# Odd attention, units 8 to 15: output operand of units 0 to 7 filled at unit 8, its products from unit 10 on, last heads in two banks

**Profiler page.** The page is one execution under the profiler, slowest core; times in us unless marked ns, Lnnn a source line. Parts: engine busy times, 40 slices in busy tenths (PEclk is TensorE's granted clock), DMA queues, the critical chain, the costliest instruction groups (busy, mean ns, idle before and its releaser), DMA issues.

```text
span 1457.9 us, 18564 instructions
## 1 busy us (share of the span) xinstructions
PE 1414.0 (97%) x6613; PEld 1163.2 (80%) x6613; DVE 1154.8 (79%) x1150; ACT 987.8 (68%) x966; POOL 51.5 (4%) x71
## 2 busy tenths in 40 slices
PE   7989999999988899999999999999999999999997
PEld 6866888887766788888888888888888888888885
DVE  4684555547586798888888888889888888888997
ACT  5564643435564677787787787787778778777775
POOL 1010100000110100000000000000000000000200
PEclk9999999999999799999999999999999999999999
DMA  9422875635343399999999999999999999999993
GB/s 334 146 88 65 300 250 180 198 119 195 125 144 118 122 391 387 384 386 387 383 372 388 386 366 388 386 369 386 387 370 380 387 382 375 388 386 360 388 387 146
DMA packets 218111, 440.15 MB, mean 302 GB/s; under 512 B 7358, under 2 KB 11504, under 8 KB 218064
## 3 DMA queue, kind: packets, MB, share of 16 engines
q1 hardware_dynamic: 213424, 424.21, 80.7%
q0 software_dynamic: 3472, 11.27, 2.2%
q10 hardware_dynamic: 1168, 4.07, 0.7%
HBM read 426.93 MB, written 12.59 MB: 301 GB/s over the span
## 4 chain that ended last, share of the span: by engine, by line
PE 90%; DVE 5%; issue 2%; ACT 2%; DMA 0%; DVEq 0%; ACTq 0%
PE bank L1656 28%; PE bank L1661 28%; PE bank L1657 28%; PE bank L2245 2%; PE bank L1840 1%; PE bank L1901 1%; PE bank L2200 0%; DMA x_sb<-in_x_dram 0%; DVE w_lo L976 0%; PE bank L2208 0%; DVE key_mask L1169 0%; PE bank L1917 0%; DVE w_lo L998 0%; ACT w_hi L446 0%; PE bank L1695 0%
## 5 line engine op out<-in xcount | busy, mean ns | idle before, releaser
L998 DVE TENSOR_TENSOR w_lo<-raw,w_hi 128x2048 fp32r<-128x2048 f32 x336 | 762.7, 2289 | 102.9 <-ACT w_hi L476 102.3
L476 ACT ACTIVATE w_hi<-raw 128x2048 fp32r<-128x2048 f32 x336 | 643.4, 1919 | 159.7 <-PE bank L1661 159.6
L1656 PE MATMUL bank<-w_hi,xg_hi 128*128 128x512 f32 x896 | 354.7, 396 | 0.9 <-DVE xg_lo L1496 0.9
L1657 PE MATMUL bank<-w_hi,xg_lo 128*128 128x512 f32 x896 | 350.0, 391 | 0.0
L1661 PE MATMUL bank<-w_lo,xg_hi 128*128 128x512 f32 x896 | 240.0, 390 | 0.1
L1656 PE MATMUL bank<-w_hi,ht_hi 128*128 128x512 f32 x528 | 207.5, 393 | 3.2 <-issue 2.5
L1657 PE MATMUL bank<-w_hi,ht_lo 128*128 128x512 f32 x528 | 206.3, 391 | 0.0
L1661 PEld LDWEIGHTS bank<-w_lo,xg_hi 128*128 128x128 f32 x896 | 168.2, 188 | 35.9 <-DVE w_lo L998 0.5
L1656 PEld LDWEIGHTS bank<-w_hi,xg_hi 128*128 128x128 f32 x896 | 168.9, 188 | 35.0 <-issue 1.1
L1657 PEld LDWEIGHTS bank<-w_hi,xg_lo 128*128 128x128 f32 x896 | 169.0, 189 | 33.8
L1656 PE MATMUL bank<-w_hi,xt_hi 128*128 128x512 f32 (+3 forms) x384 | 149.6, 394 | 3.6 <-ACT w_hi L446 3.4
(11 more groups left out here) (317 smaller groups left out, 1073.6 us busy)
## 6 DMA issues: line engine op xcount, KB each, us to landing
raw<-in_od_w_gate_e_dram SPq DMA_DIRECT2D x112, 1024.0 KB, 8.1
raw<-in_od_w_up_e_dram SPq DMA_DIRECT2D x112, 1024.0 KB, 8.7
raw<-in_od_w_down_e_dram SPq DMA_DIRECT2D x112, 1024.0 KB, 8.5
raw<-in_od_w_qkv_dram SPq DMA_DIRECT2D x12, 1024.0 KB, 5.3
raw<-in_ev_w_gate_dram SPq DMA_DIRECT2D x11, 1024.0 KB, 5.2
raw<-in_ev_w_up_dram SPq DMA_DIRECT2D x11, 1024.0 KB, 5.2
raw<-in_ev_w_down_dram SPq DMA_DIRECT2D x11, 1024.0 KB, 5.1
raw<-in_ev_w_in_dram SPq DMA_DIRECT2D x6, 1024.0 KB, 12.5
```

Of the source, the lines that this page charges most:

```text
L476: act.activation(w_hi[:, g % HL, :], raw[:, g % RAW, :], ACT.Copy).then_inc(hi_ready, 1)
L998: dve.tensor_tensor(w_lo[:, g % HL, :], raw[:, g % RAW, :], w_hi[:, g % HL, :].bitcast(F32), ALU.subtract)\
L1656: pe.matmul(out_ap, l_hi, r_hi, start=first, stop=False)
L1657: pe.matmul(out_ap, l_lo, r_hi, start=False, stop=False)
```

**Old kernel.**

| | before |
|---|---|
| median of 3 runs | 1460.18 us (1458.34 to 1462.4) |
| profiled execution, its own time | 1459.77 us |
| its span in the profile | 1457.9 us |
| PE busy | 1414.0 us, 97% |
| DVE busy | 1154.8 us, 79% |
| ACT busy | 987.8 us, 68% |
| chain that ended last: PE | 90% |
| idle of PE before the expert products of the hi tiles (L1656, w_hi by xg_hi, 896 products) | 0.9 us |

**Reference program.**

```python
def diff_mixer(h, w_qkv, lambda_q1, lambda_k1, lambda_q2, lambda_k2, g_sub, w_out, layer):
    q, k, v = jnp.split(h @ w_qkv, 3, axis=-1)
    ...
    def block(q0):
        s = jnp.einsum('bqhcd,bkhcd->bhcqk', q_slice(q, q0), k, preferred_element_type=jnp.float32) * scale
        s = jnp.where(chunk_visible(q0, S), s, NEG_INF)
        p = jax.nn.softmax(s, axis=-1)
        a = (p[:, :, 0] - lam * p[:, :, 1]).astype(v.dtype)
        return jnp.einsum('bhqk,bkhd->bqhd', a, v)
    o = sweep_query_blocks(block, S)
    o = rms_norm(o, g_sub) * (1.0 - lambda_init)
    return o.reshape(B, S, MIX_ODD) @ w_out
```

**Modification.** On TensorE, the transpositions of the operand of units 0 to 3 (`fill_o(1, 0, 0)`) move from step 2 of units 8 to 15 to a place ahead of its scores, those of units 4 to 7 from step 5 to step 2. The pieces of the output projection start at step 2 and not at 4, and 10 of the 12 run in the loop where 9 did; the transpositions for units 8 to 11 move into step 10. The last two heads' value products of units 14 and 15 go to bank 5. VectorE copies a finished bank ahead of the work beside the step and not behind it, and takes its sums of squares at later steps in pairs. The split of T_OUT1 on VectorE goes into steps 0 and 1. The normalization of units 8 to 11 moves from step 9 to 8. ScalarE calls an exponential of one column ahead of the loop, right behind the square root.

```diff
@@ ScalarE
             turn(18, 2, lambda g: turn_c(1, 0, g))
+            hi_part(T_OUT1)
             root(HEAD_MS, 8)
+            act.activation(stat[:, 95:96], ones[:, 0:1], ACT.Exp)
             turn(20, 2, lambda g: turn_c(1, 1, g))
-            hi_part(T_OUT1)
+            fill_o(1, 0, 0)
             def beside_second(i):
                 if i == 1:
                     qkv_unit(5)
                 elif i == 3:
-                    fill_o(1, 0, 0)
-                elif i == 6:
                     fill_o(1, 0, 1)
-                hi_halves(i, [(T_OUT1 + 1, 1), (T_OUT1 + 2, 4)])
+                elif i == 8:
+                    root(HEAD_MS + 8, 4)
+                hi_halves(i, [(T_OUT1 + 1, 0), (T_OUT1 + 2, 3), (T_OUT1 + 3, 9)])
             attend_odd(1, beside_second)
-            root(HEAD_MS + 8, 4)
+            hi_halves(10, [(T_OUT1 + 3, 9)])
             fill_o(1, 1, 0)
             root(HEAD_MS + 12, 4)
-            hi_part(T_OUT1 + 3)
@@ VectorE, attend_odd
+                    if i == 6:
+                        dve.wait_ge(pv, u - 2)
+                        o = z[:, 0, 512 * half:512 * half + 512]
+                        dve.tensor_copy(o, B[7][:, :]).then_inc(o_out, 1)
+                    if i in (7, 8):
+                        dve.wait_ge(o_out, 4 + 2 * half + 1)
+                        head_squares(2 * half, 2 * (i - 7))
                     beside(i)
-                    if i in (6, 10):
-                        ...
+                    if half == 1 and i == 9:
+                        dve.wait_ge(pv, u - 3)
+                        link(dve.tensor_copy(z[:, 1, 512:768], B[7][:, 0:256]))
+                        head_squares(3, 0)
+                    if i == 10:
                         dve.wait_ge(pv, u - 2)
+                        if half == 0:
+                            dve.tensor_copy(z[:, 1, 0:512], B[7][:, :]).then_inc(o_out, 1)
+                            dve.wait_ge(o_out, 6)
+                            head_squares(1, 0)
+                        else:
+                            dve.tensor_copy(z[:, 1, 768:1024], B[5][:, 0:256]).then_inc(o_out, 1)
+                            dve.wait_ge(o_out, 8)
+                        head_squares(2 * half + 1, 2)
@@ VectorE, around units 8 to 15
+            dve.wait_ge(rows_cleared, 16 * (COLS + 1))
+            head_variance(0, 2)
             head_norm(0, 2)
             turn(20, 2, lambda g: turn_c(1, 1, g))
-            lo_part(T_OUT1)
-            dve.wait_ge(rows_cleared, 16 * (COLS + 1))
+            fill_o(1, 0, 0)
             def beside_second(i):
                 if i == 1:
                     qkv_unit(5)
                 elif i == 4:
-                    fill_o(1, 0, 0)
-                elif i == 7:
                     fill_o(1, 0, 1)
-                lo_halves(i, [(T_OUT1 + 1, 3), (T_OUT1 + 2, 6)])
-                if i == 9:
+                lo_halves(i, [(T_OUT1, 0), (T_OUT1 + 1, 2), (T_OUT1 + 2, 5)])
+                if i == 8:
+                    head_variance(2, 1)
                     head_norm(2, 1)
             attend_odd(1, beside_second)
+            head_variance(3, 1)
             fill_o(1, 1, 0)
             head_norm(3, 1)
@@ TensorE
+                        dst, col = B[7], 2 * DH * (h % 4)
+                        if half == 1 and i >= 9:
+                            pe.wait_ge(masked, 6 * H)
+                            dst, col = B[5], 2 * DH * (h % 2)
                         ...
             turn_heads(20, 1, 1)
+            pe.wait_ge(unit_out[15], 2)
+            fill_o(1, 0, 0)
             some_of(ahead, 2)
             ...
                 if i < 2:
                     some_of(ahead, 2)
                 elif i == 2:
-                    pe.wait_ge(unit_out[15], 2)
-                    fill_o(1, 0, 0)
                     pe.wait_ge(unit_out[16], 2)
-                elif i == 5:
                     fill_o(1, 0, 1)
-                if i >= 4:
-                    some_of(ahead_out, (2, 1, 2, 1, 1, 1, 1)[i - 4])
+                if i >= 2:
+                    some_of(ahead_out, (1, 2, 1, 1, 2, 1, 1, 1, 0)[i - 2])
+                if i == 10:
+                    fill_o(1, 1, 0)
             attend_odd(1, beside_second)
-            some_of(ahead_out, 2)
-            fill_o(1, 1, 0)
             all_of(ahead_out)
```

More of the change, by code:

```diff
@@ L1353, in attend_odd @@
                                                  pr[:, v % 3, 0:nk], ALU.mult, ALU.add).then_inc(mixed, 1)
-                    beside(i)
-                    if i in (6, 10):
-                        g = 2 * half + (i - 6) // 4
-                        dve.wait_ge(pv, u - 2)
[L1358 to L1365, removed]
@@ L1367, in head_norm @@
-            def head_norm(g0, n):
+                    if i == 6:
[5 more added lines that the diff above has]
+                        head_squares(2 * half, 2 * (i - 7))
+                    beside(i)
+                    if half == 1 and i == 9:
+                        dve.wait_ge(pv, u - 3)
+                        link(dve.tensor_copy(z[:, 1, 512:768], B[7][:, 0:256]))
+                        head_squares(3, 0)
@@ new lines, in head_squares, with head_variance @@
+            def head_squares(g, h0):
+                for h in (h0, h0 + 1):
+                    part = z[:, g % 2, 512 * (g // 2) + 2 * DH * h:512 * (g // 2) + 2 * DH * h + 2 * DH]
+                    one = dve.tensor_tensor_reduce(z[:, g % 2, D + 2 * DH * h:D + 2 * DH * h + 2 * DH], part, part, 1.0 / (2 * DH), 0.0,
+                                                   ALU.mult, ALU.add, stat[:, HEAD_MS + 4 * g + h:HEAD_MS + 4 * g + h + 1])
+                link(one)
+            def head_variance(g0, n):
@@ L1372, in head_norm @@
                 dve.tensor_tensor(mean, mean, recip[:, 0:4 * n], ALU.add).then_inc(var_ready, 1)
+            def head_norm(g0, n):
+                mean = stat[:, HEAD_MS + 4 * g0:HEAD_MS + 4 * (g0 + n)]
                 counts["root"] += 1
@@ L2105, in attend_odd @@
                             pe.wait_ge(o_out, 4 + 2 * half + b)
+                        dst, col = B[7], 2 * DH * (h % 4)
+                        if half == 1 and i >= 9:
+                            pe.wait_ge(masked, 6 * H)
+                            dst, col = B[5], 2 * DH * (h % 2)
                         for k in range(b + 1):
-                            m = pe.matmul(B[7][:, 2 * DH * (h % 4):2 * DH * (h % 4) + 2 * DH], pt[:, v % 2, k, :],
+                            m = pe.matmul(dst[:, col:col + 2 * DH], pt[:, v % 2, k, :],
                                           z[:, k, 2 * D + 2 * DH * h:2 * D + 2 * DH * h + 2 * DH], start=(k == 0), stop=(k == b))
```

**Forecast.** TensorE was taken to set the end. Its 5.6 us idle in units 8 to 15 plus 2 us for the clock made 7.6 us, of which about 60%, 4.6 us, was expected back: 1455.6 us, range 1451.5 to 1460.

**After the run.** The kernel needs nearly the same time, 0.47% less.

| | before | after |
|---|---|---|
| median of 11 runs each | 1460.18 us (1458.34 to 1464.35) | 1453.08 us (1450.36 to 1456.5) |
| ratio after to before | | 0.9953, 95% interval 0.9943 to 0.9963 |
| profiled execution, its own time | 1459.77 us | 1454.61 us |
| its span in the profile | 1457.9 us | 1452.8 us |
| PE busy | 1414.0 us | 1413.5 us |

The account below looks back on a forecast made before the run.

Parts of the forecast that it names:

- TensorE was not kept busy in units 8 to 15: From 430 to 460 us the unit's own chain does not fill TensorE, leaving 3.53 + 0.19 + 1.86 = 5.6 us idle.
- The wait of 1.56 us for the operand's first low part: TensorE's wait in units 8 to 15, forecast to go because the operand is filled earlier.
- about 60% of 7.6 us comes back, 4.6 us: Units 8 to 15: of 5.6 us idle plus 2 us for the clock, about 60% was expected to be saved.
- the clock was put at 2 us: Granted clock 0.76 and 0.90 from 430 to 450 us costs 3.4 us, partly counted as idle; 2 us taken.
- taking VectorE's 2.29 us split off the way to the first mask helps: Start of units 8 to 15: the change takes this split off VectorE's way; no separate size given.
- the harm that the prediction had feared of VectorE's order: Splits and squares delay masks, gaps move to later steps, low clock returns longer: 1463 us; slower by over 0.3%: 0.07.
- the earlier square root and transpositions take the first of two waits and leave the second: Units 8 to 11's operand: 1.28 us table load a step earlier, transposition inside the loop; of 2.3 us waits, 1.6 stays.
- what is saved reaches the end: The experts wait on TensorE's own products, with 0.9 us idle before theirs, so the saving arrives at the kernel's end.

**Why the prediction was right in its direction and short in its size.**

**The main cause.** The change made the kernel 0.47% faster, 1460.18 to 1453.08 us, because the normed output of units 0 to 7 is ready as an operand before unit 8 begins, and TensorE then has useful pieces of the output projection in steps 2 and 3 of units 8 to 15, where it had none and so came to steps 3 and 4 before the units' own chain and the operand were ready. With that part alone put back (operand filled at steps 2 and 5, pieces from step 4, the split of T_OUT1 ahead) the kernel took 1457.93 us, 4.9 us more than with the change, and units 8 to 15 took 22.32 us from first to last scores, against 18.54 us with the change and 22.40 us before it. With only the pieces put back to step 4 the time was 1455.21 us and the stretch from unit 8's scores to the experts was 4.3 us longer in the trace, so by the trace the earlier pieces are more than half of the gain; the 2.1 us between the medians are not clear of noise.

**That TensorE was not kept busy in units 8 to 15, and that this set the end there: right.** From unit 8's scores to the first product with the operand of units 8 to 11, its idle time went from 6.8 to 2.6 us, and the stage from 36.0 to 28.5 us. The wait of 1.56 us for the operand's first low part, which was to go, is gone. All later stages up to the experts kept their length within 0.04 us each.

**That about 60% of 7.6 us comes back, 4.6 us: too small.** This is the step that fell short, in size: 7.1 us came back. The share of 60% rested on no row, and the clock was put at 2 us and then cut with it to 1.2 us. The idle time counted between 430 and 460 us was 5.6 us, of which 60% is 3.4 us; over the two stages 4.2 us went. Busy time fell by 29.23 - 25.90 = 3.33 us, of which 0.36 us are transpositions that moved ahead of unit 8. The rest, about 3 us, is for the most part work that ran at half clock before: from 435.20 to 442.03 us TensorE was busy 5.27 us at a granted clock of 0.50, which is an estimated 2.6 us too many. A gap pays twice: once as idle time and once in the products behind it. In the kernel before, the products behind the 1.56 us wait started 0.43 us apart at a granted clock of 0.50; after the change they start 0.23 us apart at 1.00. Two gaps of the kernel before, in steps 3 and 4, and its windows (window, length, busy time and instructions of PE, PEld, DVE, ACT and POOL, granted clock, DMA share, GB/s):

```profile
433.15 0.30 PE L2099 MATMUL bank<-cst,pr 128*128 128x128 f32 x1 [0.99 <-ACT pt L679]
...
435.12 0.39 PE L2099 MATMUL bank<-cst,pr 128*128 128x128 f32 x1 [0.75 <-ACT pt L679]
```

```profile
432.00:434.00 2.00, 1.01 (x11) 0.72 (x7) 1.44 (x8) 2.00 (x9) 0.00 (x0) 1.00 0.02 7
434.00:436.00 2.00, 1.18 (x7) 0.55 (x3) 1.93 (x7) 1.54 (x7) 0.00 (x0) 0.80 0.00 0
436.00:438.00 2.00, 0.51 (x1) 0.50 (x2) 1.93 (x8) 1.91 (x7) 0.00 (x0) 0.50 0.00 0
438.00:440.00 2.00, 2.00 (x6) 1.53 (x5) 0.63 (x2) 0.38 (x1) 0.00 (x0) 0.50 0.13 7
435.20:442.03 6.83, 5.27 (x15) 3.42 (x15) 3.36 (x11) 2.64 (x8) 0.00 (x0) 0.50 0.29 82
```

Levels of 0.50 and 1.00 are 1.2 and 2.4 GHz. The clock fell at 435.2 us, ahead of the 1.56 us wait, in the second of two windows in which TensorE was busy 1.01 and 1.18 of 2 us. The Trainium skill, "TensorE: Matmul & The Clock Gate", section "What's actually happening", says that a gate in front of the array passes fewer clock pulses depending on how busy TensorE has lately been. The trace agrees, here and where the pieces alone were put back to step 4: there 0.52 and 0.50 follow a window with 0.92 of 2 us busy. The clock's share is a reading of busy times, though, and was not isolated by a run: with 12 unread products in the idle steps of the kernel before, the clock fell 3.4 us later but still fell, the operand's first product came 1.0 us later, and the time was that of before, at a ratio of 0.9999. That run does show that a busy TensorE alone is no gain; the products have to be ones that are needed.

**That taking VectorE's 2.29 us split off the way to the first mask helps: wrong as put.** It was the split's wait for its high part, 1.31 us, that held up the second unit's scores, 3.02 us behind the first, and the early high part on ScalarE removed it: 2.46 us with the change. With the split left in one piece ahead of unit 8, and everything else as changed, it was also 2.46 us, though the first mask came 1.3 us later. The kernel then took 1450.97 us, and units 8 to 15 took 17.74 us, 0.80 us less than with the change; the difference in time is not clear of noise. Placed in steps 0 and 1 the split delays the mask and mix of the third unit, which is the harm that the prediction had feared of VectorE's order, at a small size. The changed order on VectorE and ScalarE by itself, with operand, pieces and end all as before, was worth 1.5 us in the trace (70.45 against 71.92 us), and in time a ratio of 0.9977 to before, with an interval of 0.9962 to 0.9992.

**That the earlier square root and transpositions take the first of two waits and leave the second: right, and small.** The first of the two waits for the last operand's low part went from 0.73 to 0.17 us, and the long one stayed (1.56 and 1.57 us). The table load for the square root moved from behind the loop into step 8, more than the one step that the prediction gave it. With the end put back (one bank, the norm a step later, transpositions behind the loop) the stage was 1.14 us longer and the time 1453.65 us, within the interval of the change. The Trainium skill, "ScalarE: Activation LUTs", section "What ACT_TABLE_LOAD costs", has about 1.28 us for the load itself and about 1.38 us of drain beside it. The trace agrees on the load, 1.28 us each time, and not on the drain: the load for the square root starts 0.02 to 0.03 us behind the instruction ahead of it, and the next one 0.01 to 0.02 us behind the load, before and after the change.

**That what is saved reaches the end: nearly.** The two stages saved 7.55 us in the trace, but unit 0 already began 1.41 us later, ahead of all changed code and behind 3.4 us at half clock (141.3 to 144.7 us) that the execution before does not have. And the experts' stage, from its first product to the scatter's, was longer by 1.1 us (496.68 to 1447.1 against 490.46 to 1442.0). The clock is at half when the experts begin, and it stayed there longer. Before and after:

```profile
496.68:500.06 3.38, 3.38 (x8) 2.73 (x9) 3.20 (x12) 1.25 (x1) 0.00 (x0) 0.50 0.16 15
```

```profile
490.46:496.16 5.70, 5.70 (x13) 4.46 (x14) 5.14 (x28) 1.42 (x2) 0.00 (x0) 0.50 0.40 130
```

Another 2.3 us at half clock is 1.2 us of full-clock work, about what the stage lost. Nothing shows it to be a debt of the change: with the split ahead of unit 8 and all else as changed there were 3.2 us of half clock and an experts' stage of 950.3 us, against 950.4 us before and 951.5 us after.

**What to carry to other kernels.**

Where a dependent chain of small units runs beside a dense product, look for the steps in which TensorE has no pieces left and make the next product's operand ready before them; counting the gap alone undersizes the gain when the granted clock falls behind it. Moving work between steps of an engine that is not the bottleneck can be a loss even if the sum is the same: ask what that engine owes the next unit at that step, and whether the moved instruction was slow itself or waited. Compare stages from their own first instruction, since the same code started up to 6 us apart between executions; here profiled times of 1453.98 and 1454.61 us hid a stretch that was 4.3 us longer in the first.

**What the runs showed of the hardware that had not been expected.**

The half-clock stretch around the router did not keep one length: from where the clock falls to where it is back it took 20.5 us in five of the eight profiled executions, before among them, and 23.9 us in three, after among them, though the program from the router on is the same. The clock also fell at different points, 2.6 to 5.4 us behind the router's start. What was left of it when the experts began was 3.0 to 6.2 us, and the experts' stage took 950.2 to 951.7 us, longer by about half of what was left longer. The stage from router to experts itself took 21.62 to 21.64 us in all but one of the eight. The exception, where the pieces alone were put back to step 4, had the earliest fall, 2.6 us behind the router's start, and 22.10 us. So where the clock falls is worth 0.5 to 1.5 us in single executions, and the totals of two profiles should not be compared below that where their granted clocks differ.
